# MLP evictions, X additions and entry parts in another order, and GpSimd making entry differences and square sums

**Trace summary.** The page is one execution under the profiler, slowest core; times in us unless marked ns, Lnnn a source line. Parts: engine busy times, 40 slices in busy tenths (PEclk is TensorE's granted clock), DMA queues, the critical chain, the costliest instruction groups (busy, mean ns, idle before and its releaser), DMA issues.

```text
span 2379.2 us, 34746 instructions
## 1 busy us (share of the span) xinstructions
PE 2249.2 (95%) x13598; PEld 2174.5 (91%) x13598; DVE 1437.1 (60%) x1946; ACT 808.0 (34%) x1115; POOL 187.8 (8%) x167
## 2 busy tenths in 40 slices
PE   8999999988999999999999999998999999999997
PEld 8998888978999999999988998998999999999996
DVE  8776674765555555555557765675555555555555
ACT  5223631552222222222225555352222222222224
POOL 0000000001100111011000000011011101110101
PEclk9999998999999999999999999999999999999999
DMA  4334323411111111111121111101111111111112
GB/s 166 107 102 121 100 80 115 148 35 50 35 37 51 53 35 35 53 53 35 35 69 45 43 47 40 50 19 37 51 53 35 35 53 53 35 35 53 53 35 74
DMA packets 59124, 140.58 MB, mean 59 GB/s; under 512 B 6416, under 2 KB 30640, under 8 KB 59056
## 3 DMA queue, kind: packets, MB, share of 16 engines
q1 hardware_dynamic: 52720, 121.84, 16.2%
q0 software_dynamic: 3888, 14.16, 1.9%
q10 hardware_dynamic: 2448, 3.64, 0.4%
HBM read 120.62 MB, written 18.99 MB: 59 GB/s over the span
## 4 chain that ended last, share of the span: by engine, by line
PE 68%; DVE 12%; DMA 7%; issue 6%; ACT 4%; POOL 2%; SPq 1%; DVEq 0%; ACTq 0%; POOLq 0%
PE acc L681 48%; PE ms L1089 9%; DMA WR<-in_w_mlp 6%; PE acc L1089 5%; DVE TT L1903 3%; DVE WL L1903 3%; PE ms L681 2%; ACT WH L1297 2%; POOL cst L650 2%; DVE TT L1906 1%; DVE XL L1906 1%; PE acc L930 1%; SPq L599 1%; DVE X L1903 1%; DVE HB L1906 1%
## 5 line engine op out<-in xcount | busy, mean ns | idle before, releaser
L681 PE MATMUL acc<-HH,WH 128*128 128x352 f32 x1536 | 516.8, 336 | 80.2 <-DVE TT L1906 72.8
L1903 DVE TENSOR_TENSOR X<-X,acc 128x1056 f32<-128x1056 f32 (+1 forms) x288 | 342.8, 1191 | 341.4 <-PE acc L681 341.4
L681 PE MATMUL acc<-HL,WH 128*128 128x352 f32 x1536 | 510.7, 332 | 0.0
L681 PE MATMUL acc<-HH,WL 128*128 128x352 f32 x1536 | 509.1, 331 | 0.0
L1903 DVE TENSOR_TENSOR WL<-WR,WH 128x512 fp32r<-128x512 f32 (+1 forms) x339 | 256.2, 764 | 299.3 <-ACT WH L1297 274.9
L681 PEld LDWEIGHTS acc<-HH,WH 128*128 128x128 f32 x1536 | 300.6, 196 | 90.9 <-DVE TT L1906 81.5
L681 PE MATMUL acc<-XH,WH 128*128 128x352 f32 x1072 | 358.3, 334 | 11.9 <-ACT XP L1498 2.5
L681 PE MATMUL acc<-XL,WH 128*128 128x352 f32 x1072 | 348.0, 325 | 0.0
L681 PE MATMUL acc<-XH,WL 128*128 128x352 f32 x1048 | 340.9, 325 | 0.0
L681 PEld LDWEIGHTS acc<-HL,WH 128*128 128x128 f32 x1536 | 300.7, 196 | 1.3
L681 PEld LDWEIGHTS acc<-HH,WL 128*128 128x128 f32 x1536 | 300.3, 195 | 0.0
(11 more groups left out here) (407 smaller groups left out, 3480.8 us busy)
## 6 DMA issues: line engine op xcount, KB each, us to landing
WR<-in_w_mlp SPq DMA_DIRECT2D x128, 512.0 KB, 3.6
WR<-in_w_stream POOLq DMA_DIRECT2D x27, 512.0 KB, 4.6
WR<-in_w_stream SPq DMA_DIRECT2D x24, 512.0 KB, 3.6
X<-in_x_t SPq DMA_DIRECT2D x8, 528.0 KB, 9.4
LA<-in_x_t SPq DMA_DIRECT2D x24, 176.0 KB, 2.5
xz_scratch<-LA SPq DMA_DIRECT2D x24, 176.0 KB, 1.8
X<-xz_scratch SPq DMA_DIRECT2D x8, 528.0 KB, 6.3
out_y_t<-X SPq DMA_DIRECT2D x12, 352.0 KB, 2.4
```

The lines of the kernel that those rows point to most:

```text
L681: return pe.matmul(out, lhs, rhs, start=start, stop=stop)
L1903: return dve.tensor_tensor(out, a, b, op)
```

**Starting point.**

| | us |
|---|---|
| three runs | 2364.07, 2370.6, 2377.54 (median 2370.6) |
| the profiled execution | 2380.95 |
| its span, first to last instruction | 2379.2 |
| TensorE busy | 2249.2 (95%) |
| VectorE busy | 1437.1 (60%) |
| ScalarE busy | 808.0 (34%) |
| GpSimd busy | 187.8 (8%) |

**Computes.**

```
def rmsnorm(x, g):
    xf = x.astype(jnp.float32)
    y = xf * lax.rsqrt(jnp.mean(xf * xf, axis=-1, keepdims=True) + NORM_EPS) * g.astype(jnp.float32)
    return y.astype(x.dtype)

def channel_mixer(x, g_norm, w_up, w_down):
    h = jnp.square(jax.nn.relu(rmsnorm(x, g_norm) @ w_up))
    return h @ w_down

def reference(...):
    for layer in range(DEPTH):
        # even: GLA and S5 heads; odd: gate and RG-LRU branch
        ...
        yp = yp + mp
        ys = ys + ms
        yp = yp + channel_mixer(yp, norm_mlp[layer], w_up[layer], w_down[layer])
        ys = ys + channel_mixer(ys, norm_mlp[layer], w_up[layer], w_down[layer])
    y_prompt = rmsnorm(yp, norm_final)
    y_sample = rmsnorm(ys, norm_final)
```

**Patch.** It has five parts.

1. In a step VectorE does c21 and f1 before the split of the next units 0 and 1, and the X additions stand between the splits, one before each: `add(0)`, unit 0, `add(1)`, unit 1, and so on. ScalarE squares the second hidden tile before it copies unit 1.
2. In the peeled first up product the same: c21 and f1 before units 3 and 4 of the second up product, and on ScalarE the Square before them.
3. In the entry the X parts are made in the order in which TensorE reads them. In layer 0 p1 is made with b11 and t1, the outer parts (b21, p2) with tiles 4 to 6, and t2, b22, t3 in runs of four behind the last X addition. In layer 1 only b11, t1, p1 and three pairs b21, p2 stand ahead of it.
4. GpSimd makes the four differences c3 of each entry and the square sums 1 to 4 in layer 0 and 1 to 6 in layer 1; VectorE keeps the rest. Its four weight sums of the entry stand between these.
5. Tables (`PARTS`, `X_COUNT`, `X_SLOT`) give the counts and places for the new orders. TensorE's instructions and their order are unchanged, and so are SyncE's loads and what each waits for.

```diff
+PARTS_LATE = [(name, 3) for name in ("b21", "p2")] + [("t2", 2), ("t2", 3)] \
+    + [(name, i) for name in ("b22", "t3", "n4") for i in range(4)]
+PARTS = ([(name, i) for i in range(4) for name in ("b11", "p1", "t1")]
+         + [(name, i) for i in range(3) for name in ("b21", "p2")] + [("t2", 0), ("t2", 1)] + PARTS_LATE,
+         [(name, i) for i in range(4) for name in ("b11", "t1")] + [("p1", i) for i in range(4)]
+         + [(name, i) for i in range(3) for name in ("b21", "p2")] + [("t2", 0), ("t2", 1)] + PARTS_LATE)
...
@@ gpsimd, weight_sums
+                def first(r):
+                    at = (1, 3, 5) if layer == 0 else (4, 5, 6)
+                    for j in range(KT - 1):
+                        if j < 4:
+                            k = X_ORDER[layer][j]
+                            read_wait(pool, f"oute{j}" if layer == 0 else f"outo{j}")
+                            pool.tensor_tensor(x_temp("c3", j), X[:, k, XW:2 * XW], X[:, k, 0:XW], ALU.subtract)\
+                                .then_inc(xs_temp, 1)
+                        if j == at[0]:
+                            s1(16)
+                        if j == at[1]:
+                            s2(0)
+                        if j == at[2]:
+                            s4(0)
+                            s3(4 * HG * layer + 3)
+                        if 0 < j <= (4 if layer == 0 else 6):
+                            pool.wait_ge(sq_done, sq_base(r) + j + 1)
+                            if j > 1:
+                                pool.wait_ge(ssq_add, SSQ_N * (r - 1) + j - 1)
+                            pool.tensor_tensor(TT[:, 3, :], TT[:, 3, :], TT[:, (j - 1) % 3, :], ALU.add).then_inc(ssq_add, 1)
...
@@ scalar, residual_mlp
                 act.wait_ge(ssq_add, SSQ_N * (r - 1) + 6)
                 snapshot(layer, 0, 1)
-                pair(3)
+                outer(3)
+                sum_of("t2", 2)
+                sum_of("t2", 3)
+                for i in range(4):
+                    b22(i)
+                snapshot(layer, 1, 3)
+                for i in range(4):
+                    sum_of("t3", i)
                 up_hi(layer, 6, 6, 2, 16, 0)
-                snapshot(layer, 1, 3)
                 up_hi(layer, 7, 7, 3, 16, 0)
...
@@ scalar, step and the peeled part
                     following(0, "u6")
+                    squared(1, i * 2 + 4)
                     following(1, "u7")
-                    squared(1, i * 2 + 4)
...
                 squared(0, 1)
+                squared(1, 2)
                 up_hi(layer, 3, 11, AFTER["u5"], None, 4)
                 up_hi(layer, 4, 12, AFTER["u6"], None, 4)
-                squared(1, 2)
...
@@ vector, residual_mlp
                     if j < 4:
-                        front(j)
+                        b11(j)
+                        if layer == 0:
+                            p1(j)
+                        t1(j)
                     else:
                         temps(j - 4)
-                    if j:
+                    if j > (4 if layer == 0 else 6):
                         sum_square(r, j)
...
-                    if j == KT - 2:
+                    if layer == 1 and j == KT - 2:
                         for i in range(4):
-                            rest(i)
+                            p1(i)
                         for i in range(3):
-                            pair(i)
-                pair(3)
+                            outer(i)
+                    if layer == 0 and 4 <= j < KT - 1:
+                        outer(j - 4)
+                sum_of("t2", 0)
+                sum_of("t2", 1)
+                outer(3)
+                sum_of("t2", 2)
+                sum_of("t2", 3)
+                for i in range(4):
+                    b22(i)
+                for i in range(4):
+                    sum_of("t3", i)
...
@@ vector, turn
                     unit_lo(layer, 19, u + 12, down_source(3))
+                    c21(m, e)
+                    f1(m, e)
...
+                    add(0)
                     following(0)
-                    c21(m, e)
+                    add(1)
                     following(1)
-                    f1(m, e)
-                    add(0)
-                    add(1)
+                    add(2)
                     following(2)
-                    add(2)
                     add(3)
                     following(3)
@@ vector, the peeled part
                 c22(0)
+                c21(0, 0)
+                f1(0, 0)
                 up_lo(layer, 3, 11, 12)
                 up_lo(layer, 4, 12, 13)
-                c21(0, 0)
-                f1(0, 0)
```

More of the change, by code:

```diff
@@ L130 @@
 X_ROWS = ((4, 5, 6, 7, 2, 3, 0, 1), tuple(range(KT)))
-X_COUNT = {"b11": lambda i: 2 * i + 1, "t1": lambda i: 2 * i + 2, "p1": lambda i: 9 + i,
-           "b21": lambda i: 13 + 5 * i, "p2": lambda i: 14 + 5 * i, "t2": lambda i: 15 + 5 * i,
-           "b22": lambda i: 16 + 5 * i, "t3": lambda i: 17 + 5 * i, "n4": lambda i: 33 + i}
-X_SLOT = {"p1": lambda i: i, "b21": lambda i: 4 + 5 * i, "p2": lambda i: 5 + 5 * i, "t2": lambda i: 6 + 5 * i,
-          "b22": lambda i: 7 + 5 * i, "t3": lambda i: 8 + 5 * i}
+PARTS_LATE = [(name, 3) for name in ("b21", "p2")] + [("t2", 2), ("t2", 3)] \
[4 more added lines that the diff above has]
+         + [(name, i) for i in range(3) for name in ("b21", "p2")] + [("t2", 0), ("t2", 1)] + PARTS_LATE)
+X_COUNT = tuple({part: n + 1 for n, part in enumerate(parts)} for parts in PARTS)
+X_SLOT = {part: n for n, part in enumerate(p for p in PARTS[1] if p[0] not in ("b11", "t1", "n4"))}
 SPLIT = {}
@@ L662, in weight_sums @@
                     pool.wait_ge(u_ready[0], LAST_UNIT + 4)
-                sums(0, None, 16, 4 * HG * layer + 3)
+                first(2 * layer + 1)
                 sums(8, 8, 32, 4 * HG * layer + 7)
@@ L1369, in residual_mlp @@
                 order = X_ORDER[layer]
-                front, rest, pair = x_split(r)
+                b11, p1, t1, outer, sum_of, b22 = x_split(r)
                 if layer == 0:
@@ L2533, in residual_mlp @@
                 order = X_ORDER[layer]
-                front, temps, rest, pair, _ = x_rests(r)
+                b11, p1, t1, temps, outer, sum_of, b22 = x_rests(r)
                 if layer == 0:
```

74 lines of the change are left out of this document (44 added, 30 removed).

**Predicted.** Bound: TensorE's 30 waits, 72.8 us, for VectorE's late eviction f1. From the profiled 2380.95 us, -104 and some +6 gave 2283; without that execution's extra 10 us, 2273; middle 2278 us, range 2262 to 2302.

**Outcome.** Change in run time: -4.5%.

The changed kernel takes 2264.4 us (median of four runs, 2259.7 to 2267.0) where the kernel before takes 2372.7 (median of four, 2364.1 to 2377.5): a ratio of 0.9545, 95% interval 0.9511 to 0.9579. The forecast was 2278 us, range 2262 to 2302.

What follows compares the result with a forecast made beforehand.

Steps and rivals of the forecast that it cites:

- Evictions ahead: MLP steps of both layers: f1 ahead of the splits ends TensorE's 30 waits, -104.0 us, 72.8 of it waiting, rest clock.
- the clean step: Full MLP step with neither wait nor low clock, taken as 44.47 us, 28 of them 1245.2 us.
- X additions between units: MLP steps: additions between the splits keep 1.6 us of cover, so no wait; costed at nothing.
- Rival B: Second to fourth down products: late X additions move the wait, 1.5 us a step, +45, 2323 us; chance 0.11.
- The peeled product: Each layer's second up product: new 3.9 us snapshot wait replaces smaller ones; +2.3 and +1.6, each +1.0 for clock.
- X parts in TensorE's order: Entries: layer 1's 2.9 us wait for the last X addition goes; t3 waits 1.4 us in each layer.
- GpSimd's share: Entries: moved differences and square sums gain between 0 and 9 us in layer 0; 0 taken, layer 1 hidden.
- The bound of -9: Layer 0 entry: if nothing is held up, the 10.1 us wait shrinks to about 1, -9 us.
- C: MLP steps: something else also holds the bank behind the eviction, so no gain, about 2370 us; chance 0.03.
- D: Both loops: TensorE without pauses gets less clock, slower; 2438 us if one matmul in seven runs low; chance 0.04.
- A: Entries pay as well: layer 0's early addition comes at 478, t3 doesn't wait, -9 and -3, 2266 us; chance 0.20.
- The base: Whole kernel's starting time: profiled execution 2380.95 us or median 2370.6, giving 2283 or 2273; the middle was taken.

Runs made afterwards that it cites:

- loop_only: The kernel before with parts 1 and 2 of the change alone, entries and peeled first up product as before: 2259.9 us, ratio 0.9519.
- after_again: The changed kernel run and profiled once more, nothing altered: 2266.1 us.
- held_longer: The changed kernel with VectorE held up ahead of f1 by multiplying rows of X by 1, six instructions in layer 0, eight in layer 1: 2403.4 us.
- peeled_alone: loop_only with part 3 alone added (c21, f1 and Square ahead of units 3 and 4 in the peeled up product): 2266.1 us.

**Why the prediction was right.**

By its own steps:

1. *Evictions ahead (-104.0).* Right in mechanism, the size 5 us short: the loops gave 109.1. The term that was off is the clean step. I took 1164.15 - 1117.31 - 2.37 = 44.47 us and measured 44.29. What I took off was only the listed wait; but a wait costs 0.1 to 0.3 us beyond its length even at full clock (46.9 to 47.1 behind waits of 2.50 us; 44.6 to 44.7 behind one of 0.19). Part of that is seen at the restart: the second matmul behind a wait starts 0.26 us behind the first, where others follow at 0.16. 28 x 0.18 is the 5 us. That the clock comes back with the wait is shown from both sides: 1.00 in 620 us on end, and low again when waits are put back.
2. *X additions between units, at nothing.* As to the cost right: no wait inside any step. But I put the whole gain down to part 1, and of the 111.9 us in loop_only 18.7 hang on part 2. Rival B feared late X additions in the new order; it is in their old order that they are late once the eviction is not.
3. *The peeled product (+2.3, +1.6, and 1.0 each for the clock).* The waits came to 4.04 and 4.05 us against 3.9, and alone the part costs 4.6 and 3.0. The clock was priced low: I took 19 chances in 30 of 1.6 us, but both waits of 4 us brought it, some 2.1 and 2.3 us (from the wait's end to the first down product 19.72 and 19.75 us, against 17.39 before). That the layer 0 entry still came out at +4.4 (forecast +4.7) is in part luck, a second error against it: the low clock behind the 10.1 us wait of before (12 matmuls in 3.66 us where others take 1.92) went as well, 1.7 us, which I had not counted. In the second profile it came back behind that wait (0.61 above), and the entry was at +5.2.
4. *X parts in TensorE's order.* Layer 1's wait of 2.9 us is gone; t3 waits 1.45 and 1.44 us (forecast 1.4). In layer 0 that holds for the first profile alone: in after_again, where TensorE came to t3 later because of the low clock ahead of it, the wait was 0.64.
5. *GpSimd's share, between 0 and -9 with 0 taken.* From the start of the entry to the first matmul behind the last X addition's wait it is 488.48 - 435.57 = 52.91 us before and 471.72 - 418.90 = 52.82 after (52.87 in after_again): nothing, as taken. What I had not seen is how it comes out: the addition starts 51.5 us into the entry, as before (51.6), but 5.1 us of the wait now lie earlier, amid the products, with 1.6 us of low clock behind them (clock 0.57 in the 4 us from 459.32; the last 48 product matmuls take 9.46 us there and 7.89 in after_again). That is why the last wait is 2.9 us in the one and 4.5 in the other. The bound of -9 was not reached, and the sharing has a large part in it: with the sums on VectorE the entry is 4.4 us shorter.

Rivals C and D fall: nothing else held the bank, and 620 us without a pause run at clock 1.00. A is out as well: the entries cost 5.2 us and did not pay.

The base: the sum gave 2283 from the profiled execution and 2273 from the median, and I took the middle, that is a base of 2376. The chance ahead of the entry shows that the median was right: that execution reached the entry at 435.6 where the mean is 427, 8.6 us later, and it lay 8.3 above the median of 2372.7. Of the 13.6 us between 2278 and 2264.4, 5.1 are the step's length, 3.3 the base, 1.2 the entries and the mixer of layer 1; the 4 us that are left lie within the spread of the runs.

**What to carry to other kernels.**

When an engine waits for an eviction, look at what stands ahead of it in the queue of the engine that makes it; a conversion of operands for the next stage that itself waits for a load can go behind, as long as the next evictions of the same queue (here the X additions) move ahead with it. Price a wait on TensorE as its length and what comes beyond it: here, with one wait in 44 us of matmuls, 0.1 to 0.4 us where the clock stayed full, 1.6 to 1.8 where it fell behind 2.5 us (every second time), and 1.4 to 3.0 behind 3.7 (every time). Before work goes from VectorE to GpSimd, charge its time to VectorE's queue: here a sum that freed 1.25 us of VectorE cost the stage 1.1.

**What was not expected of the hardware.**

- The low clock behind equal waits in the loop is regular and not chance: strictly every second step at 2.50 us, 14 of 14. In the entry, where waits of several lengths follow each other, two profiles of one kernel had it behind different waits.
- One-input VectorE instructions in place (128 x 1056) took 0.65 us each, where a VectorE sum of that shape with two inputs takes 1.25 and GpSimd's 2.5. Beside a GpSimd sum both suffer: the first five of held_longer's six took 4.26 us in place of 3.2, and the sum (128 x 512) 1.78 in place of 1.29.

```profile
1096.37 4.26 DVE L2728 TENSOR_SCALAR X<-X 128x1056 f32<-128x1056 f32 x5 [1.29 <-PE acc L1129]
1098.29 1.78 POOL L656 TENSOR_TENSOR cst<-WR 128x512 f32<-128x512 f32 x1 [29.96 <-DMA WR<-in_w_mlp]
```

- A step takes 44.21 us in the two kernels built on the kernel before without waits (loop_only, peeled_alone) and 44.29 in all those built on the changed one, to the hundredth in every step and in both layers; 2.3 us in all. TensorE's instructions are the same in both, and none waits: the 144 matmuls of the down products take 23.20 us against 23.05 in loop_only, the 132 of the up product 21.09 against 21.16. The cause was not found.
